# Hybrid diffusion block on 8 cores: inverting the three groups of 32x32 blocks in one series of VectorE operations, with two gate units ahead of the scan

### What does this kernel compute?

```python
CHUNK = 64; DN_HEADS = 4; DK = DV = 128; SEQ = 128; DEC_SEQ = 1024

def chunked_gated_delta(q, k, v, beta, log_alpha, s0):
    # blocks of CHUNK tokens; g = cumsum(log_alpha) within a block
    kb = k * beta[..., None]
    vb = v * beta[..., None]
    a_mat = eye(CHUNK) + einsum('bhnid,bhnjd->bhnij', kb, k) * dec_strict
    u_val = triangular_solve(a_mat, vb, lower=True, unit_diagonal=True)
    w_key = triangular_solve(a_mat, kb * exp(g)[..., None], lower=True, unit_diagonal=True)
    qk = einsum('bhnid,bhnjd->bhnij', q, k) * dec_incl
    q_dec = q * exp(g)[..., None]
    k_end = k * exp(g_last - g)[..., None]
    def step(s, inp):
        u_c, w_c, qk_c, qd_c, ke_c, dl_c = inp
        v_new = u_c - einsum('bhcd,bhde->bhce', w_c, s)
        o_c = einsum('bhcd,bhde->bhce', qd_c, s) + einsum('bhij,bhje->bhie', qk_c, v_new)
        s = s * dl_c + einsum('bhcd,bhce->bhde', ke_c, v_new)
        return s, o_c
    s_final, o = lax.scan(step, s0, xs)

def mixer(h, ...):
    cb, cc, cx, qkv, gate, b_logit, a_in = split(h @ w_in)
    y_conv = cb * row_conv3(cc * cx, conv_a_w, row_len)
    # forward and backward delta rule on the convolved q, k, v
    o = rmsnorm(o_f + rev(o_b), o_norm_w) * silu(gate)
    return concatenate([y_conv, o]) @ w_out, s_f, s_b
```

### Which lines change?

- `XT`, `lanes` and `ptmp` hold all three groups, and each of the 31 pairs of operations on VectorE takes the three groups at once (three times the elements). `eliminate_late` is gone from POOL, whose window convolution now follows the decays directly.
- The elimination starts after the last level and after transposes in and memsets of all three groups. Group 0 is transposed out right behind it; the transposes out of groups 1 and 2 stand in scan steps 0 to 3. `lanes_in` and `lanes_start` are gone from the scan.
- Key products of tiles 7 and 8 come one unit earlier (`PAIRS`), and so does the exponential of tile 8 (`LEVEL_EXPS`).
- Gate units 0 and 1 with the key-query products of tiles 2 to 5 stand ahead of the scan's loop on TensorE and ScalarE; gate units 2 and 3 stay in step -1.
- Buffers move, and with them two waits: for `solved` 3 ahead of the output weights' loads, and for `solved` 2 ahead of the first late `w_ada` row.

```diff
@@ -80,8 +80,8 @@
 
 K_TOKENS = {(4, 6): 0, (4, 7): 1, (5, 0): 2, (5, 1): 3, (5, 2): 4, (5, 3): 5, (5, 4): 6, (5, 5): 7, (5, 6): 8}
 
-PAIRS = {9: 5, 10: 6, 12: 7, 14: 8}
-LEVEL_EXPS = {9: 4, 10: 5, 11: 6, 12: 7, 14: 8}
+PAIRS = {9: 5, 10: 6, 11: 7, 13: 8}
+LEVEL_EXPS = {9: 4, 10: 5, 11: 6, 12: 7, 13: 8}
 V_TOKENS = U_Q + 2
 
 
@@ -245,33 +245,36 @@
 
 
     put = in_turn(blk(0), blk(12))
-    XT = [put(f"XT{g}", [P, Q, Q]) for g in range(3)]
+    XT3 = put("XT3", [P, 3, Q, Q])
+    XT = [XT3[:, g] for g in range(3)]
     M1 = put("M1", [P, 2, H, Q])
     TX = put("TX", [P, H, CH])
-    dl = []
-    for d in range(2):
-        b = {"LZ": put(f"LZ{d}", [P, H, CH]), "kv": put(f"kv{d}", [P, 2 * H, P]), "S": put(f"S{d}", [P, H, P])}
-        for nm in ("ke", "TT"):
-            b[nm] = [put(f"{nm}{d}{k}", [P, H, P]) for k in range(2)]
-        dl.append(b)
-    ptmp = put("ptmp", [P, 2, 256])
-    LANES = blk(12) - 8192
-    lanes = place("lanes", [P, Q, Q], F32, LANES)
-    put = in_turn(LANES, blk(12))
+    dl = [{"LZ": put(f"LZ{d}", [P, H, CH])} for d in range(2)]
+    LANES, LANE_STEP = blk(0) + 16384, 4 * 13312
     for d in range(2):
         dl[d]["Y"] = put(f"Y{d}", [P, H, P])
+    for d in range(2):
         dl[d]["vb"] = put(f"vb{d}", [P, H, P])
+    for d in range(2):
+        dl[d].update(kv=put(f"kv{d}", [P, 2 * H, P]), S=put(f"S{d}", [P, H, P]))
+        for nm in ("ke", "TT"):
+            dl[d][nm] = [put(f"{nm}{d}{k}", [P, H, P]) for k in range(2)]
+    ptmp = place("ptmp", [P, 3 * 256], F32, LANES + 4096)
+
+    ahead = 8448
+    lanes_all = place("lanes_all", [P, 3, LANE_STEP // 4], F32, LANES - ahead)
+    lanes = lanes_all[:, :, ahead // 4:ahead // 4 + Q * Q]
+    held = [lanes[:, g].rearrange("p (k i) -> p k i", i=Q) for g in range(3)]
     put = in_turn(blk(16), blk(20))
     qd = put("qd", [P, TD, TQ])
     PT = put("PT", [P, TD, TQ])
-    lanes_late = put("lanes_late", [P, Q, Q])
 
 
     put = in_turn(blk(12), blk(16))
     mix = put("mix", [P, KT, W10])
     X1 = put("X1", [P, KT, W10])
     qSq = put("qSq", [P, H, W10])
-    modrow_late = put("modrow_late", [P, 2, 512])
+    modrow_late = place("modrow_late", [P, 2, 512], F32, LANES + LANE_STEP)
     put = in_turn(blk(16), blk(20))
     oW = place("oW", [P, H, W10], F32, SPARE)
     oT = place("oT", [P, TT_, P], F32, Z)
@@ -589,6 +592,7 @@
 
             sp.wait_ge(s["mixc_ready"], 1)
             sp.wait_ge(s["gate_ready"], 1)
+            sp.wait_ge(s["solved"], 3)
             for u in range(U_OUT, U_OUT + SLOTS):
                 load(u)
             for d in range(2):
@@ -712,18 +716,6 @@
                     own = td(qd, LAST, d)[:, :, 0:C10]
                     last = gp.tensor_tensor(own, own, qW[:, :, ctx10], ALU.mult)
                 last.then_inc(s["qd_ready"], 1)
-
-            def eliminate_late(g):
-
-                done_with = s[f"lane{g}"]
-                for j in range(Q - 1):
-                    n, k = Q - 1 - j, j + 1
-                    tmp = ptmp[:, 1, 0:k * n].rearrange("p (k n) -> p k n", n=n)
-                    pool.wait_ge(done_with, 2 * j + 2)
-                    gp.tensor_tensor(tmp, XT[g][:, j:j + 1, k:Q].broadcast_to([P, k, n]),
-                                     lanes_late[:, 0:k, j:j + 1].broadcast_to([P, k, n]), ALU.mult).then_inc(done_with, 1)
-                    pool.wait_ge(done_with, 2 * j + 3)
-                    gp.tensor_tensor(lanes_late[:, 0:k, k:Q], lanes_late[:, 0:k, k:Q], tmp, ALU.subtract).then_inc(done_with, 1)
 
             low(0)
             pool.wait_ge(s["wl_ready"], 2)
@@ -739,8 +731,6 @@
             times_one_plus(qW[:], zq[:, :, 0:W10], s["q_ready"])
             window_decays()
             window_decayed()
-            eliminate_late(1)
-            eliminate_late(2)
             window_product()
             row_conv(zcx[:, :, 0:W10], zcc, lambda t: cst[:, C_CA + 4 * t:C_CA + 4 * t + 4], s["conv_ready"])
 
@@ -768,6 +758,8 @@
 
             def ada_rows(m):
                 act.wait_ge(s["blk_done"], U_ADA + KT * (m - 1))
+                if m == 2:
+                    act.wait_ge(s["solved"], 2)
                 if m > 3:
                     act.wait_ge(s["modps_ready"], FEATS + m - 3)
                 A(modrow_late[:, m % 2, :], ps[:, ADA_PS, :], ACT.Copy).then_inc(s["modrow_ready"], 1)
@@ -1025,9 +1017,11 @@
 
             def gate_block(x, b):
 
-                if x < 0:
+                if x < 0 and b >= 2:
                     window_block(U_GATE + b)
 
+            for b in range(2):
+                window_block(U_GATE + b)
             for x in range(-1, TT_):
                 y = x + 1
                 if x >= 2 and x % 2 == 0:
@@ -1312,49 +1306,43 @@
 
 
 
-            held = [lanes, lanes_late, lanes_late]
-
             def lanes_in(g):
-                V.transpose(XT[g][:].rearrange("p i j -> p (i j)"), AB[g][:].rearrange("p i j -> p (i j)"))
-
-            def lanes_start(g):
-                lane = s[f"lane{g}"]
-                V.memset(held[g][:], 0.0).then_inc(lane, 1)
-                dve.wait_ge(lane, 1)
-                V.memset(held[g][:].rearrange("p k i -> p (k i)")[:, 0:Q * Q:Q + 1], 1.0).then_inc(lane, 1)
+                V.transpose(XT[g].rearrange("p i j -> p (i j)"), AB[g][:].rearrange("p i j -> p (i j)"))
+
+            def lanes_start():
+                for g in range(2):
+                    V.memset(held[g], 0.0)
+                dve.wait_ge(s["low_out"], 16 * TT_)
+                V.memset(held[2], 0.0).then_inc(s["lane"], 1)
+                dve.wait_ge(s["lane"], 1)
+                V.memset(lanes[:, :, 0:Q * Q:Q + 1], 1.0).then_inc(s["lane"], 1)
 
             def eliminate(j):
-                lane = s["lane0"]
+                lane = s["lane"]
                 n, k = Q - 1 - j, j + 1
-                tmp = ptmp[:, 0, 0:k * n].rearrange("p (k n) -> p k n", n=n)
+                tmp = ptmp[:, 0:3 * k * n].rearrange("p (g k n) -> p g k n", g=3, n=n)
+                own = lanes.rearrange("p g (k i) -> p g k i", i=Q)
                 dve.wait_ge(lane, 2 * j + 2)
-                V.tensor_tensor(tmp, XT[0][:, j:j + 1, k:Q].broadcast_to([P, k, n]),
-                                lanes[:, 0:k, j:j + 1].broadcast_to([P, k, n]), ALU.mult).then_inc(lane, 1)
+                V.tensor_tensor(tmp, XT3[:, :, j:j + 1, k:Q].broadcast_to([P, 3, k, n]),
+                                own[:, :, 0:k, j:j + 1].broadcast_to([P, 3, k, n]), ALU.mult).then_inc(lane, 1)
                 dve.wait_ge(lane, 2 * j + 3)
-                V.tensor_tensor(lanes[:, 0:k, k:Q], lanes[:, 0:k, k:Q], tmp, ALU.subtract).then_inc(lane, 1)
+                V.tensor_tensor(own[:, :, 0:k, k:Q], own[:, :, 0:k, k:Q], tmp, ALU.subtract).then_inc(lane, 1)
 
             def lanes_out(g):
-                dve.wait_ge(s[f"lane{g}"], 2 * Q)
-                V.transpose(XN[g][:].rearrange("p i j -> p (i j)"), held[g][:].rearrange("p k i -> p (k i)"))
+                dve.wait_ge(s["lane"], 2 * Q)
+                V.transpose(XN[g][:].rearrange("p i j -> p (i j)"), held[g].rearrange("p k i -> p (k i)"))
 
             def lanes_end(g):
-                lane = s[f"lane{g}"]
-                V.transpose(XT[g][:], held[g][:].rearrange("p k i -> p i k")).then_inc(lane, 1)
-                dve.wait_ge(lane, 2 * Q + 1)
-                V.memset(biases[0:1, 3:4], 0.0).then_inc(s["solved"], 1)
-
-            dve.wait_ge(s["level_done"], LAST)
+                V.transpose(XT[g], held[g].rearrange("p k i -> p i k")).then_inc(s["solved"], 1)
+
             dve.wait_ge(s["blk_done"], U_Q)
-            lanes_in(0)
-            lanes_start(0)
+            level(LAST)
+            dve.wait_ge(s["level_done"], TT_)
+            for g in range(3):
+                lanes_in(g)
+            lanes_start()
             for j in range(Q - 1):
                 eliminate(j)
-                if j == 2:
-                    level(LAST)
-                if j == Q // 2:
-                    dve.wait_ge(s["vtok_ps"], TT_)
-                    lanes_in(1)
-                    lanes_start(1)
             lanes_out(0)
             lanes_end(0)
 
@@ -1445,15 +1433,10 @@
                     diagonal(y)
                     low_diagonal(y)
 
-                if x == 0:
-                    lanes_in(2)
-                if x in (1, LAST - 3):
-                    lanes_out(1 if x == 1 else 2)
-                if x == 2:
-                    lanes_end(1)
-                    lanes_start(2)
-                if x == LAST - 2:
-                    lanes_end(2)
+                if x in (0, 2):
+                    lanes_out(1 + x // 2)
+                if x in (1, 3):
+                    lanes_end(1 + x // 2)
                 if scan and x != LAST - 1:
                     new_state(0, x)
                 if pre:
@@ -1907,12 +1890,15 @@
 
             def gate_unit(x, b):
 
-                if x < 0:
+                if x < 0 and b >= 2:
                     window_unit(U_GATE + b)
                     if b < 3:
```

(7 more changed lines are left out.)

### Where does the old version spend its time?

The page is one execution under the profiler, slowest core; times in us unless marked ns, Lnnn a source line. Parts: engine busy times, 40 slices in busy tenths (PEclk is TensorE's granted clock), DMA queues, the critical chain, the costliest instruction groups (busy, mean ns, idle before and its releaser), DMA issues.

```text
span 674.0 us, 11329 instructions; the slowest of 8 cores (668.7 to 674.0 us)
## 1 busy us (share of the span) xinstructions
PE 586.7 (87%) x4510; PEld 542.1 (80%) x4510; DVE 409.8 (61%) x919; ACT 189.5 (28%) x411; POOL 183.0 (27%) x213
## 2 busy tenths in 40 slices
PE   0579899789597799769999998988879999999994
PEld 0358899789597799769778785778879999999993
DVE  2277568456868689961678886922374554445543
ACT  3643441345221432212334333343320000000003
POOL 0100147102845215498503999300000000000000
PEclk9979899899786688756789997969978888888888
DMA  8979010222544566911566766392736666666401
GB/s 245 326 201 290 34 60 10 92 104 55 115 107 127 163 204 190 297 34 63 146 203 230 251 251 208 112 318 85 248 107 207 202 207 211 204 206 209 136 1 35
DMA packets 55112, 109.43 MB, mean 162 GB/s; under 512 B 19340, under 2 KB 31188, under 8 KB 54548
## 3 DMA queue, kind: packets, MB, share of 16 engines
q1 hardware_dynamic: 52468, 103.99, 49.8%
q10 hardware_dynamic: 2592, 4.72, 1.8%
HBM read 101.64 MB, written 7.05 MB: 161 GB/s over the span
## 4 chain that ended last, share of the span: by engine, by line
PE 56%; DVE 22%; POOL 6%; ACT 6%; SPq 4%; issue 3%; DMA 3%; ACTq 0%; DVEq 0%
PE ps L2027 17%; PE ps L2018 8%; DVE acc L1208 5%; PE ps L1650 5%; PE ps L1777 5%; PE ps L1861 4%; DMA araw<-wts 3%; POOL lanes_late L726 3%; POOL ptmp L723 3%; DVE ptmp L1331 3%; SPq L479 3%; PE ps L1958 3%; DVE lanes L1334 3%; PE ps L1652 2%; DVE acc L1206 2%
## 5 line engine op out<-in xcount | busy, mean ns | idle before, releaser
L1650 PE MATMUL ps<-hH,wH 128*128 128x384 f32 x216 | 78.7, 364 | 2.4 <-ACT zp L857 2.4
L1652 PE MATMUL ps<-hL,wH 128*128 128x384 f32 x216 | 76.2, 353 | 0.0
L1543 DVE SCALAR_TENSOR_TENSOR fa<-ps,cst,fa 128x120 f32<-128x120 f32 (+1 forms) x176 | 60.7, 345 | 6.2
L613 POOL TENSOR_TENSOR wL<-raw,wH 128x1024 fp32r<-128x1024 f32 x8 | 19.5, 2437 | 134.9 <-ACT wH L761 134.9
L1650 PE MATMUL ps<-hH,wL 128*128 128x384 f32 x216 | 52.5, 353 | 0.0
L1536 DVE TENSOR_SCALAR fa<-ps,cst 128x128 f32<-128x128 f32 x22 | 7.7, 351 | 73.0 <-PE ps L2027 73.0
L1777 PE MATMUL ps<-uW,raw 128*128 128x212 f32 (+1 forms) x192 | 49.5, 432 | 1.6 <-ACT zp L857 1.6
L1091 ACT ACTIVATE fa<-fa 128x144 f32<-128x144 f32 x22 | 7.1, 323 | 152.4 <-DVE fa L1543 152.4
L1777 PEld LDWEIGHTS ps<-uW,raw 128*128 128x128 f32 x192 | 45.8, 261 | 2.7 <-issue 2.1
L723 POOL TENSOR_TENSOR ptmp<-XT,lanes_late 128x31 f32<-128x31 f32 (+15 forms) x62 | 36.2, 584 | 39.0 <-DVE lanes_late L1324 34.3
L1650 PEld LDWEIGHTS ps<-hH,wH 128*128 128x128 f32 x216 | 43.1, 200 | 4.4 <-issue 4.3
(11 more groups left out here) (304 smaller groups left out, 1307.7 us busy)
## 6 DMA issues: line engine op xcount, KB each, us to landing
raw<-wts SPq DMA_DIRECT2D x61, 512.0 KB, 4.5
wF<-wts SPq DMA_DIRECT2D x50, 512.0 KB, 4.8
wX<-wts SPq DMA_DIRECT2D x24, 512.0 KB, 4.4
kv<-tok_d SPq DMA_DIRECT2D x18, 512.0 KB, 5.8
araw<-wts SPq DMA_DIRECT2D x16, 512.0 KB, 10.2
X<-xT SPq DMA_DIRECT2D x4, 1152.0 KB, 13.1
tok_d<-stage ACTq DMA_DIRECT2D x18, 256.0 KB, 2.8
gbA<-grow_d SPq DMA_DIRECT2D x18, 128.0 KB, 5.0
```

The lines of the kernel that those rows point to most:

```text
L1543: last = V.scalar_tensor_tensor(out, lat[:, dx:dx + COLS, rows_in], w(dy, dx), out, ALU.mult, ALU.add)
L1650: last = M(bank3(side, n), lhs, hH[k][:, c], start=(k == 0 and not lo), stop=bool(lo and k == KT - 1))
L1652: M(bank3(side, n), lhs, hL[k][:, c], start=False, stop=False)
```

### How fast was the old version?

| stretch, us | what runs | PE busy, us | DVE busy | POOL busy | granted PE clock |
|---|---|---|---|---|---|
| 225 to 245 | last levels, first window units | 20.00 | 12.87 | 4.22 | 0.75 |
| 245 to 270 | group 0 on DVE, window units | 25.00 | 23.95 | 12.62 | 0.81 |
| 270 to 291.5 | group 0 ends on DVE | 12.27 | 20.21 | 12.96 | 0.70 |
| 291.5 to 322 | step -1, group 1 on POOL | 29.81 | 8.91 | 27.21 | 0.65 |
| 322 to 356 | scan | 33.95 | 24.65 | 6.96 | 0.84 |
| 356 to 372 | scan | 16.00 | 14.11 | 6.58 | 1.00 |
| 372 to 414 | scan, group 2 on POOL | 39.30 | 33.77 | 38.08 | 0.99 |
| 414 to 458 | end of the scan, window convolution on POOL | 39.62 | 26.06 | 12.00 | 0.77 |
| 458 to 492 | output projection | 26.61 | 13.38 | 0.00 | 0.95 |
| 492 to 674 | channel mixer | 172.44 | 90.44 | 0.00 | 0.81 |

### Faster or slower?

The edit cost 2.3% of the run time.

The kernel after takes 659.31 us (median of 4; 659.15 to 659.57) against 647.77 us for the kernel before: 11.5 us more by the medians. The ratio is 1.0229 (95% interval 1.0189 to 1.0269). The forecast was 657 us with a range of 645 to 666. Some executions of either kernel take several per cent longer, with a lower clock on one die; the ratios here leave them out, and the medians hold them.

The account below looks back on a forecast made before the run. The prediction took VectorE to bound the kernel ahead of the scan, and TensorE to be nearly always busy in it. Its terms, +26 - 7 - 8 - 1 = +10 us, cut to +8, gave 657 us, range 645 to 666.

Parts of the forecast that it names:

- Cost of one operation: VectorE series ahead of the scan: 1.07 ns per element plus some 0.19 us per operation; about 46 us undisturbed for three groups.
- Stretched operations: VectorE series ahead of the scan: POOL working beside it again adds about 15 us, so it ends near 314 us.
- The gate units ahead of the scan: Two gate units and their products fill TensorE's idle time before the scan; step -1 becomes about 7 us shorter.
- The 8 us booked for the scan: Scan steps: the POOL wait, its transpose, stretched operations and two transposes in or memsets go, saving about 8 us.
- The 1 us booked for the end: End of the kernel: it may gain 1 us.
- +26: Start of the scan: first products come near 317 us in place of 291.5, 26 us later.
- the cut: Whole kernel: +10 us lowered to +8 us, since POOL may disturb the longer series less.
- The faster outcome: POOL starts earlier, hardly stretching the series, which ends near 300 us; whole about 642 us; over 1% faster, chance 0.15.

### Why was the prediction right?

**The main cause.** The change makes the kernel slower because the inverses of all three groups now stand on VectorE ahead of the scan, where TensorE waits for them. The series (the 31 pairs of operations that invert the blocks) takes 64.0 us, and first products of the scan come at 318 us instead of 290 (means of cores). Of these 28 us, 18.3 are the longer series and 9.9 its later start, behind the last level, whose work stood inside the series before. With only one of the three groups in the same operations, from the same start, the series took 39.8 us, first products came at 294.0 us, and the kernel took 634.38 us in place of 659.31. That is a run with two thirds of the inversion left out, so it prices the elements and is no version to use: some 24 us of series are 24 us of first products and 22 to 25 us of the whole.

**Cost of one operation.** The prediction read a price of 1.07 ns for an element and about 0.19 us besides from two operations of before, and estimated 46 us for the undisturbed series. With POOL silent the series took 46.2 us. The Trainium skill, page "VectorE: DVE Perf Modes", section "The TRN2 errata — SBUF-src ops pay a fixed extra latency per instruction", gives (N+151)/0.96 ns for a float32 `tensor_tensor` add of N elements, which makes an estimate of 957 ns for 768 elements. The trace agrees, with 0.96 us for both the multiply and the subtract.

**Stretched operations.** The prediction expected some 15 us for operations of VectorE that take longer beside POOL's work, as before, with the start near 253 us and the end near 314. Measured were 17.8 us, 254.4 and 318.4 us. With POOL's convolution held back until the series was over, the series fell from 64.0 to 57.2 us and the kernel from 659.31 to 653.92 us (about 4 us by the ratios). The rest was lost in step -1, which took 24.6 us in place of 21.0 with the convolution beside it. The convolution used to run late in the scan; with the inversions gone from POOL's queue it ran beside the series. The prediction counted its leaving the scan as a gain and booked nothing for its arrival beside the series. The Trainium skill, page "SBUF — State Buffer", section "SBUF: two separate sides", says that an operation of VectorE with two SBUF inputs and one of GpSimd that reads SBUF take a shared port pair in turn: "starts first gets the pair for the whole instruction; the other fully blocks". The traces agree: a subtract of 693 elements took 3.22 us beside a POOL operation of 2.63 us, and the multiply ahead of it, with as many elements, 0.88 us.

**What is given back.** The gate units ahead of the scan were booked at 7 us, as a step -1 that is 7 us shorter. This step of the prediction holds only in part. Step -1 took 24.1 us before (24.9 over all eight cores) and 21.0 us after, 3 to 4 us less in the mean. Before, it takes 22.5 to 22.7 us on five cores with a granted clock of 0.91 or 0.92 and 28.6 to 28.8 us on three with 0.71 or 0.72. After, it takes 19.4 to 19.7 us on the four cores with 0.70 or 0.71 and 22.2 to 23.1 us on the four with 0.58 to 0.62. So at the same clock of 0.71 it is 9 us shorter, but no core runs it at 0.92 any more, and on cores 2, 4 and 5 (22.6 us before, 22.2 to 23.1 us after) nothing is gained. As a part of the whole the units are near their 7 us all the same: put back into step -1 in the kernel after, they cost 8.2 us (667.49 us; about 10 us by the ratios), and moved alone in the kernel before they gained 6.3 us (640.19 against 646.49 us; ratio 0.9895). With them put back, TensorE worked on the slowest core for 28.1 of the 28.8 us of the step, at a clock of 0.71.

The 8 us booked for the scan were right: 134.8 us before, 126.5 us after. The five kernels without inversions on POOL have 125.3 to 126.5 us there, and the two with them 134.1 and 136.2 us (means of eight cores). A wait of 4.1 us for POOL and the stretched operations of the later steps are gone; how the 8 us divide between them was not tried. The 1 us booked for the end did not come: 186.1 us before and 186.0 us after, from the first output product to the last instruction.

**The sum.** Booked were +26 - 7 - 8 - 1 = +10 us, cut to +8 because POOL might disturb the longer series less. Measured are +11.5 us by the medians, and 14.8 us by the ratio of 1.0229. Two terms had the wrong size: the cut, as POOL disturbed the series by 17.8 us where 15 had been booked, and the 7 us of step -1, of which the mean core gave 3 to 4. That the forecast of 657 us came within 2.3 us of 659.31 is partly luck, as the change was put at +8 us, between a half and three quarters of what was measured. The core means give +28.0 - 3.1 - 8.3 - 0.1 = +16.5 us; the slowest core sets the time and moves less than that. A reading that fits, but was not tried by itself: three of eight cores of before had the slow step -1, and no core has it after the change. In the executions behind the ratios the slowest core lies 6.6 to 7.0 us above the mean of its cores before and 4.5 us after, which takes 2 us or so off the difference.

**The other side.** The faster outcome needed a series that ended near 300 us. Even with POOL silent it took 46.2 us, so from its start at 254.4 us it would have ended at 300.6; POOL was not silent. A higher clock later, as a return for the idle time, did not appear either: the channel mixer has 0.98 and 144.9 us of TensorE time before, 0.98 and 144.8 us after.

### What carries over to other kernels?

Work that a slow engine does beside a stage that does not wait for it is cheap. Before it moves to a faster engine, ask in which stage it will stand there, and who waits for that engine at that time. Fusing three series into one saves only the fixed part of each operation (an estimate of 0.16 us, from 0.19 us for 31 elements and 0.43 us for 256), not the elements. And where the slow engine's other work lands also counts: the convolution that was moved up lengthened the series beside it, and step -1 when it was moved behind the series. A change of several parts should be measured part by part: here the move of the two gate units alone gives 640.19 us, 1.05% under before, while the fused series with the gate units back in step -1 takes 667.49 us, 3.9% over before.

### What was unexpected of the hardware?

- One step with the same instructions ran at a granted clock of 0.91 or 0.92 on five cores and 0.71 or 0.72 on three of the same execution, and took 22.6 and 28.7 us. Why the cores differ was not tried and stays open.
- Ahead of step -1 TensorE had idled 38.6 us at a granted clock of 0.51, close to its lower level of 1.2 GHz; in step -1, with 16.8 us of work in 22.2 us, the clock stayed at 0.62, and in the first full step of the scan it was 1.00 again.
- The 32x32 transposes of 1024 columns take 1.22 to 1.25 us with contiguous operands and 1.86 to 1.99 us where the source is read with a stride.
- VectorE and POOL stretch each other's operations: the series of 62 operations took 46.2 us with POOL silent and 64.0 us with it at work, and one POOL operation of 72 elements took 0.31 us ahead of the series and 0.91 us beside it (durations on POOL are rough).
